# The first tiles of a decoder layer by two queues, high parts first, and a transpose moved by a unit

## What was changed

x's first two tiles are issued by ScalarE's queue, behind par; SyncE's queue starts with the two halves of unit 0. x, xs and unit 0 are laid out on the host so that each transfer reads one contiguous piece of HBM. In the first unit the four products of high by high are issued as soon as both high parts are there, then low x, then the low weights. The block-diagonal gate weights rgw lose their zero blocks (256 KB in place of 512). turn_oc moves from unit 1 to unit 2 of group 2; VectorE takes the four gsum parts before split_lo(8), and HGRN's norm before split_lo(10) and (11); ScalarE copies y_own after HGRN's squares and root, and split_hi(13) comes before the copy of the turned output. pair_sum waits for each half by itself.

```diff
         xin, xtok = at(PG_XIN, KT, S), at(PG_XTOK, 4, D)
         hg_f, hg_b, f_t, hg_k = (at(p, 4, S) for p in (PG_HGF, PG_HGB, PG_FT, PG_HGK))
         rg_x, rg_m, rg_xc, rg_u, rg_a = (at(p, 4, S) for p in (PG_RGX, PG_RGX, PG_RGXC, PG_RGU, PG_RGA))
-        rgw = arena[:, 1024 * PG_RGW:1024 * PG_RGW + 1024].rearrange("p (g j n) -> p g j n", g=2, j=4)
+        rgw = arena[:, 1024 * PG_RGW:1024 * PG_RGW + 512].rearrange("p (g j n) -> p g j n", g=2, j=4)
         sb_k, stick, sb_v = at(PG_SBK, 4, S), at(PG_STICK, 4, S), at(PG_SBV, 4, S)
         sums = at(PG_SUMS, 2, S)
         stick_hi, stick_lo = rounded("stick_hi", PG_GI, [P, 4, S]), rounded("stick_lo", PG_STICK, [P, 4, S])
...
                 elif event is not None:
 
                     sp.wait_ge(unit_used, U_V + event[1] + 1)
-                sp.dma_start(raw_tile(U), wu[U]).then_inc(raw_there(U)[0], 16)
+                sp.dma_start(raw_tile(U), wu[U - 1]).then_inc(raw_there(U)[0], 16)
 
             for k in range(2):
-                sp.dma_start(xin[:, k], xt[:, k]).then_inc(x_in[0] if k else x_first, 16)
-                sp.dma_start(raw_tile(0)[:, 512 * k:512 * k + 512], wu[0][:, 512 * k:512 * k + 512]).then_inc(
+                sp.dma_start(raw_tile(0)[:, 512 * k:512 * k + 512], w0_in[k]).then_inc(
                     raw_there(0)[0] if k else first_half, 16)
             for q in range(1, 4):
-                sp.dma_start(xin[:, 2 * q:2 * q + 2], xt[:, 2 * q:2 * q + 2]).then_inc(x_in[q], 16)
+                sp.dma_start(at(PG_XIN + q, 1024), xt[q - 1]).then_inc(x_in[q], 16)
                 load_unit(q)
             for b in range(4):
-                sp.dma_start(xtok[:, b], xs_in[:, b]).then_inc(xs_got[b], 16)
+                sp.dma_start(xtok[:, b], xs_in[b]).then_inc(xs_got[b], 16)
 
             for U in (4, FULL_UNITS[5], *range(5, FULL_UNITS[5]), *range(FULL_UNITS[6], U_G)):
                 load_unit(U)
...
                 act.wait_ge(unit_used, FULL_UNITS[4 + b] + 1)
                 mark(a_.activation(whi[:, b], xtok[:, b], ACT.Copy), hi_act)
 
+
             act.dma_start(par[:], par_in_).then_inc(par_in, 16)
+            act.dma_start(xin[:, 0], x0_in[0]).then_inc(x_first, 16)
+            act.dma_start(xin[:, 1], x0_in[1]).then_inc(x_in[0], 16)
             tables(EXP_LN_SET)
             act.wait_ge(par_in, 16)
             for k in range(2):
...
             split_hi(9)
             split_hi(10)
             split_hi(11)
-            act.wait_ge(rg_out, 4)
-            mark(a_.activation(y_own[:, 0], rg_m[:, :, PREV:S], ACT.Copy), ya_ready)
             act.wait_ge(unit_used, U_I + 4)
             for j in range(2):
                 step(a_.activation(q_t[:, P * j:P * j + P], pown[:, 0, P * j:P * j + P], ACT.Square,
...
             after()
             mark(a_.activation(hg_ss[:], hg_ss[:], ACT.Sqrt, bias=epsb[:], scale=1.0 / P), on_a)
             tables(EXP_LN_SET)
+            act.wait_ge(rg_out, 4)
+            mark(a_.activation(y_own[:, 0], rg_m[:, :, PREV:S], ACT.Copy), ya_ready)
             split_hi(12)
+            split_hi(13)
             act.wait_ge(oc_t, 1)
             mark(a_.activation(as_turned(y_own[:, 2].rearrange("p k t -> p (k t)")), by_head(pc[:, 0:256]),
                                ACT.Identity, scale=hgain), yc_ready)
-            split_hi(13)
             split_hi(14)
             split_hi(15)
 
...
             starts = [b.rearrange("p j (c n) -> p j c n", n=OWN)[:, :, :, 0] for b in (rg_a, rg_m)]
             step(v.tensor_tensor(starts[0], starts[0], first[:, 0:1].to_broadcast((P, 4, S // OWN)), ALU.mult))
             mark(v.tensor_tensor(starts[1], starts[1], first[:, 1:2].to_broadcast((P, 4, S // OWN)), ALU.max), rg_mult2)
-            split_lo(8)
             for i in range(4):
                 gsum_part(i)
+            split_lo(8)
             dve.wait_ge(rg_mult, 1)
             step(v.tensor_tensor(rg_u, rg_u, rg_m, ALU.mult))
             split_lo(9)
             dve.wait_ge(dve_step, n["dve_step"])
             for j in range(4):
                 mark(v.tensor_tensor_scan(rg_m[:, j], rg_a[:, j], rg_u[:, j], 0.0, ALU.mult, ALU.add), rg_out)
-            split_lo(10)
-            split_lo(11)
             dve.wait_ge(on_a, 1)
             step(v.reciprocal(hg_rstd[:], hg_ss[:]))
             after()
...
                 c = slice(P * j, P * j + P)
                 mark(v.scalar_tensor_tensor(yc_tok[:, c], pown[:, 0, c], hg_rstd[:, j:j + 1], yc_tok[:, c],
                                             ALU.mult, ALU.mult), o_normed)
+            split_lo(10)
+            split_lo(11)
             split_lo(12)
             split_lo(13)
             split_lo(14)
...
                     wait_unit(FULL_UNITS[F])
                 for kk in range(2):
                     k = 2 * u + kk
-                    if F == 0:
-                        pe.wait_ge(*((lo_dve, 1) if kk else (lo_first, 1)))
-                    if group == 0:
+                    if group == 0 and F:
                         pe.wait_ge(h_lo, k + 1)
                     w = [x[:, 512 * kk:512 * kk + 512] for x in (whi[:, F % RING], low_tile(FULL_UNITS[F]))]
                     h = [x[:, k] for x in (hhi, hlo)]
+                    if F == 0:
+
+                        parts = (((0, 0), (h_hi, k + 1), (hi_act if kk else hi_first, 1)), ((0, 1), (h_lo, k + 1)),
+                                 ((1, 0), (lo_dve if kk else lo_first, 1)))
+                        for (of_w, of_h), *there in parts:
+                            for event in there:
+                                pe.wait_ge(*event)
+                            for j in range(4):
+                                last = mm(pacc[:, j], w[of_w][:, j * P:(j + 1) * P], h[of_h],
+                                          start=(k == 0 and of_w + of_h == 0), stop=False)
+                        continue
                     for j in range(4):
                         if kk == 1 and j == 2 and late:
                             late()
...
                 return last
 
             def pair_sum(i):
-                pe.wait_ge(squared, (2, 3, 5)[i])
                 if i == 1:
+                    pe.wait_ge(squared, 3)
                     mm(pside[:, 1:2], pairs[:], ss[1], start=True, stop=True).then_inc(sums_done, 1)
                 else:
                     left, right = ss_left_right[i]
+                    pe.wait_ge(squared, (1, None, 4)[i])
                     mm(pside[:, i:i + 1], pairs[:], left, start=True, stop=False)
+                    pe.wait_ge(squared, (2, None, 5)[i])
                     mm(pside[:, i:i + 1], pairs[:], right, start=False, stop=True).then_inc(sums_done, 1)
 
             def rstd_rows(blocks):
...
                 for g, r in ((0, 0), (1, 1), (0, 1), (1, 0)):
                     rows = slice(OWN * r, OWN * r + OWN)
                     to = OWN * (r if g == 0 else 1 - r)
-                    last = mm(pacc[to:to + OWN, (2 * j + g) % 4], rgw[rows, g, j, rows], rg_xc[rows, j],
+                    last = mm(pacc[to:to + OWN, (2 * j + g) % 4], rgw[rows, g, j], rg_xc[rows, j],
                               start=True, stop=True)
                 last.then_inc(rg_gate, 1)
 
...
             pe.wait_ge(gate_ready, 2)
             value_tile(0)
             full_unit(2, 0)
-            full_unit(2, 1, turn_oc)
-            full_unit(2, 2)
+            full_unit(2, 1)
+            full_unit(2, 2, turn_oc)
             full_unit(2, 3)
             pe.wait_ge(o_normed, 2)
             pe.wait_ge(gate_ready, 3)
...
 
 def _build():
     nc = bass.Bass("TRN2", target_bir_lowering=False, dynamic_dma_scratch_size=1024)
-    shapes = {"xt": (P, KT, S), "xs": (P, 4, D), "xo": (P, 512), "wu": (NU, P, 1024), "par": (P, 45),
-              "gains": (P, 3, 512), "rgw": (P, 2, 4, P), "first": (2, S // OWN)}
+    shapes = {"x0": (2, P, S), "w0": (2, P, 512), "xt": (3, P, 2 * S), "xs": (4, P, D), "xo": (P, 512),
+              "wu": (NU - 1, P, 1024), "par": (P, 45), "gains": (P, 3, 512), "rgw": (P, 2, 4, OWN), "first": (2, S // OWN)}
     args = [nc.dram_tensor(f"in_{k}", s, F32, kind="ExternalInput").ap() for k, s in shapes.items()]
     args.append(nc.dram_tensor("out_y", (P, 512), F32, kind="ExternalOutput").ap())
     trunk(nc, *args)
...
+    units = _weight_units(a(w_in), a(w_branch), a(w_out), a(w_up), a(w_down))
+
+    w0 = np.ascontiguousarray(units[0].reshape(P, 2, 512).transpose(1, 0, 2))
+    wu = np.ascontiguousarray(units[1:])
...
+    rgw = np.stack((a(rg_w_a)[0], a(rg_w_x)[0])).reshape(2, 4, 2, OWN, OWN)
+    rgw = np.ascontiguousarray(rgw.transpose(2, 3, 0, 1, 4).reshape(P, 2, 4, OWN))
...
+        x_t = padded.T.reshape(KT, P, S)
+        xt = np.ascontiguousarray(x_t[2:].reshape(3, 2, P, S).transpose(0, 2, 1, 3).reshape(3, P, 2 * S))
...
-        xs_tok = np.ascontiguousarray(padded.reshape(4, P, D).transpose(1, 0, 2))
...
+        xs_tok = np.ascontiguousarray(padded.reshape(4, P, D))
```

(21 more changed lines are left out.)

## What the kernel has to compute

```python
h = rms_norm(x, ln_gains[l, 0])
proj = h @ w_in[l]
(rg_x, sb_q, sb_k, sb_v, hg_q, hg_f, hg_i, hg_g, gate_a, gate_b, gate_c) = jnp.split(proj, split_points, axis=-1)
y_a = rg_lru(causal_depthwise_conv(rg_x, conv_w[l], conv_b[l]), ...)
y_b = stick_breaking_attention(...)
y_c = hgrn2_branch(hg_q, hg_f, hg_i, hg_g, ...)   # o / rms(o) * norm_gain * silu(g)
merged = sigmoid(gate_a) * (y_a @ w_branch[l, 0]) + sigmoid(gate_b) * (y_b @ w_branch[l, 1]) + sigmoid(gate_c) * (y_c @ w_branch[l, 2])
x = x + rms_norm(merged @ w_out[l], ln_gains[l, 1])
h2 = rms_norm(x, ln_gains[l, 2])
m = jnp.square(jax.nn.relu(h2 @ w_up[l])) @ w_down[l]
x = x + rms_norm(m, ln_gains[l, 3])
```

## The kernel as it stood

| | |
|---|---|
| time, median of 3 runs | 262.37 us (260.1 to 264.04) |
| the profiled execution's own time | 262.08 us |
| its span, slowest core | 260.5 us (cores 255.7 to 260.5) |
| TensorE matmul busy | 246.3 us, 95% of the span |
| VectorE busy | 114.5 us, 44% |
| ScalarE busy | 111.6 us, 43% |
| chain that ended last | PE 87%, DVE 5%, DMA 2%, issue 2%, ACT 1% |
| HBM read | 79.20 MB, 305 GB/s over the span |

### Its profile

One profiled execution on the slowest core, in us unless ns is written; L12 is line 12 of the kernel. 1 busy time (PEld: TensorE's weight loads), 2 busy tenths in 40 slices (PEclk: granted clock), 3 DMA queues, 4 the chain that ended last, 5 costly groups with the idle time before them and its releaser, 6 DMA issues.

```text
span 260.5 us, 4468 instructions; the slowest of 8 cores (255.7 to 260.5 us)
## 1 busy us (share of the span) xinstructions
PE 246.3 (95%) x1544; PEld 165.4 (63%) x1544; DVE 114.5 (44%) x179; ACT 111.6 (43%) x171; POOL 17.3 (7%) x47
## 2 busy tenths in 40 slices
PE   5599999999999999999899999999969999999993
PEld 5488876877643456998688988754633333466661
DVE  0476356997988694299527057013150000000002
ACT  3479479981529648980521381720030111100001
POOL 3004700022220000000000010100000000000000
PEclk9999999999999999999999999999977999999999
DMA  5999999999999999999999989999999999999911
GB/s 94 319 329 307 319 337 311 336 333 337 335 326 296 321 344 338 336 353 318 287 342 340 328 257 289 332 331 311 352 328 338 328 325 338 334 337 312 356 54 42
DMA packets 22774, 79.76 MB, mean 306 GB/s; under 512 B 2784, under 2 KB 3040, under 8 KB 22752
## 3 DMA queue, kind: packets, MB, share of 16 engines
q1 hardware_dynamic: 22608, 79.45, 92.6%
q10 hardware_dynamic: 144, 0.02, 0.1%
HBM read 79.20 MB, written 0.26 MB: 305 GB/s over the span
## 4 chain that ended last, share of the span: by engine, by line
PE 87%; DVE 5%; DMA 2%; issue 2%; ACT 1%; DVEq 0%; SPq 0%; ACTq 0%
PE pown L1123 20%; PE pacc L1081 8%; PE pacc L1083 7%; PE pacc L1082 7%; PE pacc L1143 7%; PE pc L1143 5%; PE pown L1096 4%; PE pacc L1123 3%; DMA arena<-in_wu 2%; PE pown L1143 2%; DVE arena L945 2%; PE pacc L1224 2%; PE pacc L1267 1%; PE pown L1083 1%; PE pown L1082 1%
## 5 line engine op out<-in xcount | busy, mean ns | idle before, releaser
L1081 PE MATMUL pacc<-hhi,whi 128*128 128x512 f32 x96 | 39.5, 411 | 3.1 <-DVE low L735 2.8
L1082 PE MATMUL pacc<-hlo,whi 128*128 128x512 f32 x96 | 38.4, 400 | 0.0
L1083 PE MATMUL pacc<-hhi,low 128*128 128x512 f32 x96 | 38.4, 400 | 0.0
L1123 PE MATMUL pown<-arena 128*64 128x512 f32 x128 | 31.1, 639 | 0.3 <-ACT arena L685 0.3
L1042 DVE TENSOR_TENSOR arena<-pacc,gains 128x256 f32<-128x256 f32 x1 | 0.4, 424 | 54.0 <-ACT arena L679 54.0
L1123 PE MATMUL pown<-arena,hown 128*64 128x512 f32 x96 | 23.9, 601 | 0.0
L1081 PEld LDWEIGHTS pacc<-hhi,whi 128*128 128x128 f32 x96 | 18.7, 195 | 8.1 <-issue 4.3
L1143 PE MATMUL pacc<-arena 128*64 128x256 f32 x160 | 23.8, 380 | 0.0
L725 DVE TENSOR_TENSOR low<-arena,whi 128x1024 fp32r<-128x1024 f32 x15 | 18.2, 1221 | 11.1 <-ACT whi L446 10.9
L446 ACT ACTIVATE whi<-arena 128x1024 fp32r<-128x1024 f32 x15 | 15.6, 1055 | 13.3 <-PE pacc L1083 11.0
L1083 PEld LDWEIGHTS pacc<-hhi,low 128*128 128x128 f32 x96 | 18.6, 194 | 4.1
(11 more groups left out here) (275 smaller groups left out, 397.1 us busy)
## 6 DMA issues: line engine op xcount, KB each, us to landing
arena<-in_wu SPq DMA_DIRECT2D x139, 512.0 KB, 15.8
arena<-in_xs SPq DMA_DIRECT2D x4, 512.0 KB, 15.9
arena<-in_xt SPq DMA_DIRECT2D x3, 512.0 KB, 10.1
arena<-in_xt SPq DMA_DIRECT2D x2, 256.0 KB, 5.0
arena<-in_wu SPq DMA_DIRECT2D x2, 256.0 KB, 6.3
arena<-in_rgw SPq DMA_DIRECT2D x1, 512.0 KB, 17.3
gains<-in_gains SPq DMA_DIRECT2D x1, 512.0 KB, 18.2
x_tok<-in_xo SPq DMA_DIRECT2D x1, 256.0 KB, 17.0
```

Of the source, the lines that this page charges most:

```text
L1081: mm(bank, left[0], right[0], start=(k == 0), stop=False)
L1082: mm(bank, left[0], right[1], start=False, stop=False)
L1083: last = mm(bank, left[1], right[0], start=False, stop=(k == KT - 1))
L1123: last = mm(bank[OWN * half:OWN * half + OWN], tile, raw_tile(U)[:, 512 * half:512 * half + 512], start=(k == 0), stop=(k == n_k - 1))
```

## Measured

Change in run time: -1.0%.

| | before | after |
|---|---|---|
| median of 9 runs each, side by side | 261.67 us (260.1 to 264.26) | 259.38 us (258.76 to 259.76) |
| ratio | | 0.9896, 95% interval 0.9866 to 0.9927 |
| span of the profiled execution, slowest core | 260.5 us | 257.8 us |
| its cores | 255.7 to 260.5 us | 255.6 to 257.8 us |
| PE busy | 246.3 us | 245.6 us |

The ratio is a gain of 2.7 us. The slowest cores of the two profiled executions differ by as much, the means of their eight cores by 1.3 us (257.9 and 256.6). Ratios, and the means over several runs further down, leave disturbed runs out.

What follows compares the result with a forecast made beforehand. TensorE, busy for 95% of the span, was taken to set the time, if transfers keep up. Start 1.6, middle 0.9 + 0.2 and end 0.5 sum to 3.2 us, so 259.2 us, range 256.6 to 261.8 us.

Steps and rivals of the forecast that it cites:

- Middle: HGRN's turn, moved a unit later, no longer holds TensorE (0.9 us); the value product waits less for VectorE's sums (0.2 us).
- End: At the two sums of pairs on the chain, a left product runs before the right half is squared: 0.24 us each, 0.5 in all.
- Room for the weights to keep up: Near the end, weight transfers have some 4 us of lead, the gain takes most; past that TensorE waits for the last unit.
- Start: Ahead of TensorE's first product: three savings bring it earlier, together 1.6 us.
- the low part off the path: Before the first product: with high times high first, VectorE's low part of the weights leaves the path, 0.7 us.
- the weights first on their queue: At the start: the first half unit of weights is issued 0.44 us earlier, at 1.06 instead of 1.50 us.
- contiguous pieces landing sooner: At the start: contiguous weight pieces, beside x on another queue, may land 0.5 us sooner, a twelfth of 6.06 us.
- strongest way to a slower kernel: At the start: x's first tiles, after par and sharing 16 DMA engines, land about 2 us later; time 264.5 us.
- what follows the first product is moved and not shortened: After the first product: the work that follows only shifts earlier, so the start's 1.6 us counts in full.

## Review

### Why the prediction was right in its time and wrong in its start

The predicted 259.2 us stands 0.2 us from the measured 259.38. That closeness is in part luck. The forecast took 3.2 us off a kernel of 262.37 us, half from the start and half from the middle and end; measured side by side, the kernel before took 261.67 us, and the ratio of 0.9896 is a gain of 2.7 us. The start gave far less than its 1.6 us, the rest a little more than its own 1.6 us, and the lower base hid part of the difference. The main cause of the gain is not the start. With everything but the new start (the turn of HGRN's output moved by a unit, VectorE's and ScalarE's order around it, the sums of pairs half by half) the kernel gains 1.9 us (ratio 0.9928, interval 0.9892 to 0.9964); with the new start alone it gains 0.5 us (ratio 0.9982, interval 0.9945 to 1.0019, so it isn't clear of nothing).

**Middle, 0.9 us from the turn and 0.2 us ahead of the value product predicted: right.** In the profile before, TensorE waited 0.9 us for the normalized output that it turns, and 0.3 us ahead of the value product. Both waits are gone after. From the value product to the attention's score products it took 29.6 us on every core before and 28.6 us on every core after.

**End, 0.5 us from the sums of pairs predicted: right.** The chain of each norm had the two products of pair_sum one after the other, 0.35 and 0.24 us; after the change it has one of 0.37 us. Twice 0.22 us. With the 1.0 us and the 0.3 us of the middle that makes 1.7 us read from the traces, beside the 1.9 us measured.

**Room for the weights to keep up: right here, and near its end.** The DMA share in 248 to 250 us fell from 0.27 to 0.12, and no wait for a unit shows after group 0. In a later job on another chip, where the kernel before took 263.83 us, there was no such room: TensorE waited 0.2 to 1.4 us for its last weights on five of eight cores of the kernel before with the new layout alone, and on six with the changed kernel whose first tile of x was issued ahead of par. That is the limit that the prediction named.

**Start, 1.6 us predicted: this step failed.** It added three savings on the way to the first product: the low part off the path (0.7 us), the weights first on their queue (0.44 us), and contiguous pieces landing sooner (0.5 us). The first product was to come at 7.7 us on the slowest core. It came at 9.26 us; over the cores the mean went from 8.66 to 8.93 us.

- The savings are real. With the low part back ahead of the products the first one came 0.8 us later in the mean, and the kernel took about 1.2 us more by the ratios (0.9942 and 0.9896, from two jobs, with intervals that overlap). With x and unit 0 laid out contiguously and the gate weights narrower, in the old order and on the old queues, the first half unit landed 3.8 us after its issue in the mean instead of 5.4 (3.1 instead of 6.1 on core 7); the prediction's 0.5 us was too small. In the changed kernel, where it is first on its queue, it landed at 4.1 us in the mean instead of 6.9.
- What the sum put at nothing is what x's new queue costs. x's first tile, behind par (22.5 KB) on ScalarE's queue, landed 6.3 us after its issue on the slowest core and 6.0 in the mean, and ScalarE began on x at 7.55 us in the mean, against 5.26 before. The weights had been there since 4.1 us. Put back on SyncE's queue, with all else as changed, x landed at 4.3 us, ScalarE began on it at 4.60 us and the first product came at 6.39. The prediction named x landing 2 us later as its strongest way to a slower kernel and gave a time over 2% slower a chance of 0.04: that delay came, and the other savings covered it. The Trainium skill (Trainium Kernel Development and Optimization, Key Constraints) says that transfers from all queues run on the same 16 engines and interleave, and that issuing from several engines only saves issue time. The landings agree: x's tile came 0.2 to 0.7 us after the second half unit, which was issued on SyncE's queue at the same moment and which nothing needed yet. With x's tile issued ahead of par it landed 1.8 us sooner (5.7 us in the mean), but then par came at 8.0 us, and ScalarE waits for par first.
- That what follows the first product is moved and not shortened is the second part that failed. Unit 1 can't start before its own low part, and that was done at 14.7 to 15.4 us in the mean of every kernel but one, whenever the first product came (15.9 us with x's first tile issued ahead of par). Before the change unit 1 started at 16.34 us in the mean, so an earlier start had about 1 us to give. With x on SyncE's queue and the first product at 6.39 us, TensorE waited 1.2 to 3.3 us before unit 1, and two of eight cores then fell to a granted clock of 0.5 (1.2 GHz); the slowest core of that execution took 258.9 us, the fastest 254.1. The metric counts the slowest core, and this kernel was no faster (ratio 0.9934) than the changed one, whose first product comes 2.5 us later in the mean, or the one with the old start (0.9928).
- The new start may still give something on late cores. Alone it takes 0.6 us from the slowest core and 0.2 from the mean one, over nine runs, which isn't clear of nothing. The latest first product was 11.04 us in the execution before and 9.34 after, but 9.49 in another execution with the old start. The two parts alone add up to 2.4 us, and the 0.3 us that are missing lie within the intervals.

Open: whether x's 16 KB pitch or the half unit's 4 KB pitch made the transfers slow before, as the layouts were changed together; that SyncE's second piece is what x's tile shares the engines with, which wasn't tried by taking it away; and why the contiguous layout with the narrower gate weights gained 1.6 us by itself (ratio 0.9939, interval 0.9904 to 0.9974) when the whole new start, which has both, gained 0.5. The intervals overlap. x's late landing takes back part of it, and in the job of that run the weights were late at the end, so that 256 KB less could count, which was not separated.

### What to carry to other kernels

Count a saving at the start only up to the next piece that must land: read when the second unit's parts are ready, and take the smaller of the two. Where the slowest of eight cores is timed, ask what a change does to the latest core and to the clock after a new wait, not to the mean. When one piece of a pair is moved to another queue, add up when both land: the first product needed x's tile and a half unit, and with the half unit 2.8 us sooner but x's tile 2.5 us later it came no sooner in the mean. Here pieces that stood second on their queue landed some 5 to 7 us after their issue when the other queue had a second piece too, so what the chain waits for first belongs at the head of its queue, with nothing large and unneeded issued beside it. And before an experiment on one transfer, look at what else its reader waits for: with x first and par second, ScalarE waited for par.

### What the runs showed of the hardware

- Contiguous pieces of 256 KB (rows of 2 KB without a gap) landed 3.8 us after their issue in the mean of eight cores (3.1 us on core 7); the same rows at a pitch of 4 KB took 5.4 us (6.1 on core 7) from the same place in the queue. The Trainium skill (DMA: Bandwidth & Descriptors, Latency and other measured facts) tells of rates that fall at row pitches of 512 KiB and more and advises to lay tiles out contiguously. Here the loss showed with pitches of 4 KB (the half unit) and 16 KB (x's tile ahead of it) together, in the first microseconds, while eight cores began to load.
- A transfer of 22.5 KB took 3.2 us in the mean at the head of ScalarE's queue and 6.5 us behind one of 256 KB. The one of 256 KB took 4.6 us at the head and 6.0 us behind the small one.
- The speed of TensorE's first products differs from core to core at the same code. Four products took 1.17 us on core 0 of the changed kernel and 2.04 us on core 6:

```profile
7.98 1.17 PE L1081 MATMUL pacc<-hhi,whi 128*128 128x512 f32 x4 [1.63 <-ACT whi L462]
```

```profile
9.26 2.04 PE L1081 MATMUL pacc<-hhi,whi 128*128 128x512 f32 x4 [2.68 <-ACT whi L462]
```

  Core 0 had waited 1.6 us after its warm-up products, core 6 2.7 us. Core 6 got to unit 1 at 17.66 us, core 0 at 15.50: 1.3 us later at the first product had become 2.2 us.
- After nearly the same wait, the clock fell on some cores and not on others. With x on SyncE's queue all eight cores waited before unit 1: the two that waited longest, 3.3 and 3.0 us, fell to 1.2 GHz, and the six that waited 1.2 to 2.7 us stayed at 2.4. With the layout alone changed, one core fell after 2.2 us (granted clock 0.57 over 16 to 20 us) and another stayed at 1.00 after 2.3.
